# Value rows of an expert layer: a dense weight matrix for every pair of tiles, or gathered rows for five of nine tiles

## The chip, the cores and the metric

The kernel runs on one core of one Trainium2 chip. The metric is the device time of one execution in microseconds. A trace of one execution, taken by the hardware profiler, is read beside it.

## What is computed

One step of a one-layer encoder for 1024 prompt tokens and 64 sample tokens, all in float32: modulation, a projection, stick-breaking attention and pooling, an output projection, and then the expert layer, which is all that the change touches. For each token h, with 8 heads:

```python
q = (hb @ w_query).reshape(PEER_BLOCK, PEER_HEADS, 2, KEY_HALF)
s1, s2 = scores of both halves of q against 128 keys each
v1, i1 = lax.top_k(s1, 16)
v2, i2 = lax.top_k(s2, 16)
best, sel = lax.top_k(all 256 sums v1 + v2, 16)
idx = i1 * 128 + i2 at sel          # one of 16384 experts
gate = jax.nn.softmax(best, axis=-1)
ug = jnp.take(u_tab, idx, axis=0)
vg = jnp.take(v_tab, idx, axis=0)
act = jax.nn.gelu(einsum('td,thkd->thk', hb, ug))
out = einsum('thk,thkd->td', gate * act, vg)
```

Each token picks 8 x 16 = 128 experts. Every expert has a row of 1024 numbers (4 KB) in u_tab and one in v_tab. The output is normalised, scaled and added to the input.

## The kernel before, in words

The tokens are nine tiles: tiles 0 to 7 with 128 prompt tokens each, tile 8 with the 64 sample tokens. The expert layer is the function `experts` (from L1151). It begins while TensorE still computes the queries and scores (L1402, L1416), which go to memory (`s_d`) and come back a head at a time (`s_t`).

Units and slots. A unit is one head of one tile. `search(u)` (L1662) on VectorE finds the 16 experts of each token with the maximum, index and replace instructions (L1649 to L1659), makes the index list from one-hot rows (L1677, L1683, L1691) and asks ScalarE for the exponentials of the gates. A slot is one expert number for the 128 tokens of a tile: there are 1024 slots for the prompt tiles, and 64 for the sample tile, whose tokens lie twice on the partitions. For each slot POOL issues an indirect gather (`gather`, L1346) of 128 rows of u_tab, one per token, into a ring of `URING` = 7 buffers `urow`, and VectorE multiplies it with the token's h in PSUM and sums (`products`, L1743). ScalarE makes the gelu of a unit's 16 sums, VectorE the weights. VectorE's own order is written out: products of unit u, search of unit u + 2, weights of u.

Value rows. They are not gathered for the prompt tiles. For a pair of tiles (PAIRS = 4) the kernel builds the dense matrix of weights, 16384 experts x 256 tokens, which fills two large tiles `low` (`w_q_sb`) and `high`, and multiplies it with all of v_tab. The build: TensorE transposes the picks and weights (L1441, L1445), ScalarE copies them (`iT`, `wT`, L1528, L1531). Then in 64 groups of four tokens two one-hot sets are made, one of them times the weight (VectorE L1723 and L1729; for each second group POOL makes the weighted set, L1358), TensorE multiplies them to the 128 x 128 matrix of a token (L1458), and ScalarE copies the group out (`dense_out`, L1523). `build_step` ties two groups to one slot: the first 32 slots after a pair's last slot carry the build. In POOL's queue the gather of such a slot stands ahead of the four one-hot instructions of the step (`hot`, L1349). Then 128 chunks of v_tab, 512 KB each, come through a ring of `VRING` = 3 buffers by SyncE's queue (`chunk`, L1315), with four matmuls of 128 x 512 for each (L1470), into `ps_y`. `norm` (L1546) and `finish` close a tile and use SyncE's queue for its input and output.

Sample tile. After its 64 slots of u_tab POOL gathers 64 times from v_tab with the same index list, and VectorE adds them up (`sample_rows`, L1786, L1789).

Everything that stands in a queue or an engine's stream waits in order. POOL's stream above all: a gather waits until its ring buffer is free, and whatever stands behind it waits too.

## Time and profile before

| | |
|---|---|
| runs, us | 4389.11, 4393.34, 4401.25; median 4393.34 |
| profiled execution, us | 4387.85, its span 4386.1 |
| TensorE busy | 3383.6 us, 77% |
| VectorE busy | 2665.4 us, 61% |
| POOL busy | 1647.4 us, 38% |
| ScalarE busy | 778.8 us, 18% |
| moved | 999.53 MB, mean 228 GB/s |
| mean granted TensorE clock | 0.844 |

The page divides the span in 40 slices of 110 us. The digits are tenths of busy time, the line of the clock tenths of the full 2.4 GHz. Slices 0 to 7 are the layers ahead of the experts; the first product of an expert row stands at 944.8 us. Everything behind that is the stage of the change.

### The profile page before, as it was taken

The numbers are of one execution on the slowest core, as the hardware profiler recorded it, in microseconds if no ns is written. First come the engines' busy times: TensorE is split into PE (matmuls) and PEld (weight loads), VectorE is DVE, ScalarE is ACT, GpSimd is POOL, SyncE is SP. The second block draws the span as 40 slices with busy tenths as digits, with TensorE's granted clock in tenths as the row PEclk, the third lists the DMA queues.
The fourth block names the chain that finished last, engine by engine and source line by source line (L and its number), as shares of the span: only waits on it lengthen the run. The fifth ranks groups of instructions, "written<-read, shape, count | busy, mean of one in ns | idle before, by whom it ended". The sixth has DMA issues, their size and how long they took to land.

```text
span 4386.1 us, 32413 instructions
## 1 busy us (share of the span) xinstructions
PE 3383.6 (77%) x9628; PEld 1753.1 (40%) x9628; DVE 2665.4 (61%) x6655; ACT 778.8 (18%) x1629; POOL 1647.4 (38%) x1711
## 2 busy tenths in 40 slices
PE   8998899689710448999644999954699994469998
PEld 2454555245510444443344444433443443344443
DVE  2113553459999447888754888865588886576300
ACT  1004673212211111000121110012101002220000
POOL 0001201224544654444456444445644444555100
PEclk9999999789755558999755999975699995669999
DMA  9104103348887227999722999952399993249743
GB/s 351 54 18 126 36 0 134 117 170 331 311 301 264 67 67 301 385 395 399 271 80 72 382 395 395 392 192 74 135 396 391 389 390 118 78 163 401 284 153 134
DMA packets 312547, 999.53 MB, mean 228 GB/s; under 512 B 46032, under 2 KB 69328, under 8 KB 310190
## 3 DMA queue, kind: packets, MB, share of 16 engines
q0 software_dynamic: 166048, 604.09, 36.8%
q1 hardware_dynamic: 131540, 372.84, 23.0%
q10 hardware_dynamic: 14784, 20.57, 1.4%
q8 instruction: 73, 1.20, 0.1%
q14 instruction: 102, 0.84, 0.1%
HBM read 965.80 MB, written 31.31 MB: 227 GB/s over the span
## 4 chain that ended last, share of the span: by engine, by line
DMA 24%; DVE 21%; PE 19%; POOL 12%; issue 5%; ACT 0%; SPq 0%; ACTq 0%
DMA urow<-in_u_tab,place 20%; PE ps_y L1470 9%; POOL urow L1346 6%; DVE urow L1743 6%; POOL hot L1358 5%; PE ps_y L1402 5%; PE ps_dense L1458 5%; DMA vrow<-in_v_tab 2%; DVE hot L1729 2%; DMA urow<-in_u_tab,place_s 1%; DVE const L1653 1%; DVE hot L1723 1%; DVE onehot L1677 1%; DVE picks L1691 1%; DVE i L1659 1%
## 5 line engine op out<-in xcount | busy, mean ns | idle before, releaser
L1743 DVE CUSTOM_DVE_ANT_0 urow<-urow,ps_h 128x1024 f32<-128x1024 f32 x1088 | 1290.0, 1219 | 740.8 <-DMA urow<-in_u_tab,place 621.2
L1346 POOL DMA_INDIRECT urow<-in_u_tab,place x1024 | 967.7, 945 | 1126.0 <-DVE dots L1743 881.3
L1470 PE MATMUL ps_y<-vrow,w_q_sb 128*128 128x512 f32 x2048 | 915.2, 603 | 30.5 <-DMA vrow<-in_v_tab 26.1
L1470 PE MATMUL ps_y<-vrow,high 128*128 128x512 f32 x2048 | 902.4, 598 | 19.1 <-DMA vrow<-in_v_tab 17.8
L1458 PE MATMUL ps_dense<-hot 128*128 128x128 f32 x2048 | 474.0, 415 | 540.5 <-DVE hot L1729 474.7
L1458 PEld LDWEIGHTS ps_dense<-hot 128*128 128x128 f32 x2048 | 425.3, 312 | 589.6 <-DVE hot L1729 500.6
L1358 POOL TENSOR_SCALAR hot<-const,iT,wT 128x128 f32<-128x128 f32 x512 | 456.1, 895 | 484.1 <-PE ps_dense L1458 400.2
L1470 PEld LDWEIGHTS ps_y<-vrow,w_q_sb 128*128 128x128 f32 x2048 | 380.8, 191 | 562.9 <-issue 407.6
L1470 PEld LDWEIGHTS ps_y<-vrow,high 128*128 128x128 f32 x2048 | 381.3, 190 | 539.8 <-issue 425.6
L1402 PE MATMUL ps_y<-high,w_q_sb 128*128 128x512 f32 (+1 forms) x768 | 280.7, 535 | 53.1 <-ACT high L1586 51.6
L1516 ACT ACTIVATE gelu<-dots 128x16 f32<-128x16 f32 (+1 forms) x72 | 15.5, 215 | 1325.4 <-DVE dots L1743 1325.2
L1523 ACT ACTIVATE w_q_sb<-ps_dense 128x256 f32<-128x256 f32 x256 | 98.0, 383 | 804.6 <-PE ps_dense L1458 804.6
L1402 PEld LDWEIGHTS ps_y<-high,w_q_sb 128*128 128x128 f32 x768 | 147.8, 230 | 176.7 <-issue 121.4
L532 PE MATMUL ps_z<-hT,w_in_sb 128*128 128x512 f32 (+1 forms) x576 | 189.7, 489 | 4.6 <-DVE hT L450 4.6
L1441 PE MATMUL ps_dense<-const,picks 128*128 128x128 f32 x16 | 4.5, 434 | 232.9 <-DVE wts L1762 232.9
L1723 DVE TENSOR_TENSOR hot<-const,iT 128x512 f32<-128x512 f32 x256 | 176.1, 688 | 5.8 <-ACT wT L1531 3.6
L1766 DVE TENSOR_SCALAR msq<-msq 128x1 f32<-128x1 f32 (+1 forms) x9 | 1.3, 148 | 249.9 <-ACT rs L1536 249.9
L1729 DVE TENSOR_SCALAR hot<-const,iT,wT 128x128 f32<-128x128 f32 x512 | 143.1, 352 | 0.0
L1079 POOL TENSOR_TENSOR xo<-xo,ot 128x1024 f32<-128x1024 f32 (+1 forms) x9 | 21.1, 2343 | 310.7 <-DVE ot L1043 310.7
L532 PEld LDWEIGHTS ps_z<-hT,w_in_sb 128*128 128x128 f32 x576 | 94.8, 192 | 96.0 <-issue 88.1
L627 POOL MEMSET kTs<- 128x384 f32 x1 | 0.4, 418 | 322.1 <-POOLq L346 322.1
L826 DVE SCALAR_TENSOR_TENSOR spt<-ps_s,lt 128x512 f32<-128x512 f32 (+3 forms) x108 | 56.8, 526 | 97.9 <-ACT lt L782 95.1
(203 smaller groups left out, 3144.0 us busy)
## 6 DMA issues: line engine op xcount, KB each, us to landing
vrow<-in_v_tab SPq DMA_DIRECT2D x512, 512.0 KB, 6.8
ada<-in_w_ada SPq DMA_DIRECT2D x12, 2048.0 KB, 14.4
urow<-in_u_tab,place POOLq DMA_INDIRECT x1024, 8.5
w_in_sb<-in_w_in SPq DMA_DIRECT2D x8, 1024.0 KB, 18.0
w_q_sb<-in_w_query SPq DMA_DIRECT2D x8, 1024.0 KB, 15.1
s_d<-high SPq DMA_DIRECT2D x32, 256.0 KB, 6.6
s_t<-s_d ACTq DMA_DIRECT2D x64, 128.0 KB, 6.5
x<-in_x_p ACTq DMA_DIRECT2D x8, 512.0 KB, 6.5
```

The source lines that it names most:

```text
L532: last = nc.tensor.matmul(z[:, 0:n], w_in[:, k, w0:w0 + P], hT[:, k, c0:c0 + n], start=(k == 0), stop=(k == KC - 1))
L826: op = nc.vector.scalar_tensor_tensor(out=spt[m % NS][:, c], in0=ps_z[m % NZ][:, c], scalar=0.0, in1=lt[m % NS][:, c], op0=ALU.max, op1=AL ...
L1346: nc.gpsimd.indirect_dma_start(uring[q % URING][:, :], None, A[table][:, :], bass.IndirectOffsetOnAxis(ap=places, axis=0)).then_inc(u_full ...
L1358: last = nc.gpsimd.tensor_scalar(p2[g % 2][:, t, :], iota, iT[:, 0, col:col + 1], wT[:, col:col + 1], ALU.is_equal, ALU.mult)
L1402: last = nc.tensor.matmul(ps_y[1][:, 512 * side:512 * side + n], w_q[:, k, (2 * h + side) * P:(2 * h + side + 1) * P], h2T[:, k, c0:c0 + n ...
L1458: last = nc.tensor.matmul(ps_b[g % 2][:, t * P:(t + 1) * P], p1[g % 2][:, t, :], p2[g % 2][:, t, :], start=True, stop=True, skip_group_che ...
L1470: last = nc.tensor.matmul(ps_y[t][:, 512 * half:512 * (half + 1)], dense[c // 64][:, c % 64, t * P:(t + 1) * P], vring[j % VRING][:, 512 * ...
L1523: last = nc.scalar.activation(dense[half][:, :, 4 * j:4 * j + 4], src, ACT.Copy)
L1653: own.add(nc.vector.match_replace(rep, v[:, 0:8], src, LOWEST))
L1723: last = nc.vector.tensor_tensor(p1[g % 2][:, :, :], iota[:, None, :].broadcast_to([P, 4, P]), iT[:, 1, 4 * jj:4 * jj + 4, None].broadcast ...
L1729: last = nc.vector.tensor_scalar(p2[g % 2][:, t, :], iota, iT[:, 0, col:col + 1], wT[:, col:col + 1], ALU.is_equal, ALU.mult)
L1743: nc.vector.tensor_tensor_reduce(out=row[:, :], in0=row[:, :], in1=ps_h[:, :], scale=1.0, scalar=0.0, op0=ALU.mult, op1=ALU.add, accum_out ...
```

## The change

Only tiles 1, 2 and 4, 5 get a dense matrix. The table `JOBS` names seven jobs: rows of tile 0, dense for 1 and 2, rows of 3, dense for 4 and 5, rows of 6, of 7, of 8. In a row job each token's 128 value rows are gathered onto the 128 partitions (`gather_v`), one indirect transfer of 512 KB per token, through the same ring of three buffers `vrow` as the chunks. TensorE multiplies them with a stationary tile of 32 columns, of which one holds the token's weights and the others zeros (`zrow`), so that the sum falls on one row of 32 output partitions; tokens k and k + 1 go to different groups of 32 columns (`rows_job`), and they are processed in pairs: the wait is for both. POOL sets the weights into `zrow` every 16 tokens. `ROWS_AT` says behind which slot of u_tab a token's gather stands: for job 0 from slot 138 one in 1.92 slots, for job 2 from slot 640 and job 4 from slot 1026 one per slot, for the other jobs behind all slots. The sample tile is such a job too, with 64 tokens in two column groups; its sums on VectorE go.

`URING` is 5 instead of 7. In the build VectorE makes both one-hot sets of a group in one instruction, ScalarE puts the weight on one of them (`hot_weights`), and POOL has no part in it. The search runs for two units at a time and is cut into pieces, two of which stand behind each product; gates, gelu and weights are made once per tile.

```diff
-URING = 7
+URING = 5
 VRING = 3
-LA = 2
-PAIRS = NT // 2
...
+GROUPS = 64
+ZCOLS = 16
+JOBS = (("rows", (0,)), ("dense", (1, 2)), ("rows", (3,)), ("dense", (4, 5)), ("rows", (6,)), ("rows", (7,)),
+        ("rows", (8,)))
+ROWS_AT = {0: (138, 64, 123), 2: (640, 1, 1), 4: (1026, 1, 1), 5: (2000, 1, 1), 6: (3000, 1, 1)}
+FINISH_AT = {0: 402, 1: 634, 2: 644, 3: 784, 4: 1022, 5: 1030}
+COPIES_AT = {0: 129, 1: 385, 2: 632, 3: 769, 4: 1018}
...
+def job_items(jb):
+    return tile_rows(JOBS[jb][1][0]) if JOBS[jb][0] == "rows" else NCH
...
+def items_behind(q):
+    found = []
+    for jb, (start, num, den) in ROWS_AT.items():
+        n = job_items(jb)
+        found += [(jb, k) for k in range(n) if start + k * den // num == q]
+    return found
...
+def build_behind(q):
+    for jb, (kind, tiles) in enumerate(JOBS):
+        if kind == "dense" and 0 <= q - SLOTS * (tiles[1] + 1) - 2 < BUILD_STEPS:
+            return jb, q - SLOTS * (tiles[1] + 1) - 2
+    return None
...
+            for jb, (kind, tiles) in enumerate(JOBS):
+                if kind == "rows":
+                    finish_to(tiles[0])
+                    continue
...
-            def hot(m, j):
-                g = m * GROUPS + 2 * j + 1
-                if j == 0:
-                    pool.wait_ge(it_read, 2 * (m + 1))
-                if g >= 2:
-                    pool.wait_ge(b_done, g - 1)
-                for t in range(4):
-                    col = 4 * (g - m * GROUPS) + t
-                    last = nc.gpsimd.tensor_scalar(p2[g % 2][:, t, :], iota, iT[:, 0, col:col + 1],
-                                                   wT[:, col:col + 1], ALU.is_equal, ALU.mult)
-                last.then_inc(hot_pool, 1)
...
-            for k in range(SLOTS // 2):
-                gather("v_tab", NSLOT + k, idx0[:, k:k + 1])
...
+            def gather_v(jb, k):
+                i, t = first_item(jb) + k, JOBS[jb][1][0]
+                quads = 2 if t == NT else 4
+                if k == 0:
+                    pool.wait_ge(it_read, reads_before(jb + 1))
+                if k % ZCOLS == 0:
+                    if i:
+                        pool.wait_ge(v_used, first_item(jb) if k < 2 * ZCOLS else i - ZCOLS)
+                    per = ZCOLS // quads
+                    e = k % (2 * ZCOLS)
+                    to = zrow[:, 0:32 * 32].rearrange("p (e m) -> p e m", m=32)[:, e:e + ZCOLS, 31]
+                    src = wT[:, 0:tile_rows(t)].rearrange("p (g j) -> p j g", g=quads)
+                    nc.gpsimd.tensor_copy(to.rearrange("p (j g) -> p j g", g=quads),
+                                          src[:, k // quads:k // quads + per, :]).then_inc(z_set, 1)
+                if i >= VRING:
+                    pool.wait_ge(v_used, i - VRING + 1)
+                tau = 32 * (k % quads) + k // quads
+                nc.gpsimd.indirect_dma_start(vring[i % VRING][:, :], None, A["v_tab"][:, :],
+                                             bass.IndirectOffsetOnAxis(ap=idxT[:, tau:tau + 1], axis=0))\
+                    .then_inc(v_full["rows"][i % VRING], 16)
+            for q in range(NSLOT):
+                gather_u(q)
+                for jb, k in items_behind(q):
+                    gather_v(jb, k)
+            for jb, (start, num, den) in ROWS_AT.items():
+                for k in range(job_items(jb)):
+                    if start + k * den // num >= NSLOT:
+                        gather_v(jb, k)
...
+            def rows_job(jb):
+                t = JOBS[jb][1][0]
+                n = tile_rows(t)
+                quads = 2 if t == NT else 4
+                if t >= 2:
+                    pe.wait_ge(y_done, t - 1)
+                zbase = 1 + sum(job_items(i) // ZCOLS for i in range(jb) if JOBS[i][0] == "rows")
+                for k in range(0, n, 2):
+                    if k % ZCOLS == 0:
+                        pe.wait_ge(z_set, zbase + k // ZCOLS + 1)
+                    for kk in (k, k + 1):
+                        i = first_item(jb) + kk
+                        pe.wait_ge(v_full[kinds[i]][i % VRING], taken(i))
+                    for half in range(2):
+                        for kk in (k, k + 1):
+                            i, j, cg, e = first_item(jb) + kk, kk // quads, kk % quads, kk % (2 * ZCOLS)
+                            last = nc.tensor.matmul(ps_y[t % 2][32 * cg:32 * cg + 32, 512 * half:512 * (half + 1)],
+                                                    zrow[:, 32 * e + 31 - j:32 * e + 63 - j],
+                                                    vring[i % VRING][:, 512 * half:512 * (half + 1)],
+                                                    start=(j == 0), stop=(j == 31), skip_group_check=True)
+                            if half:
+                                last.then_inc(v_used, 1)
...
+            def hot_weights(jb, j):
+                g = GROUPS * dense_number(jb) + j
+                act.wait_ge(hot_dve, g + 1)
+                for t in range(4):
+                    last = nc.scalar.activation(hots[g % 2][:, 0, t, :], hots[g % 2][:, 0, t, :], ACT.Copy,
+                                                scale=wT[:, 4 * j + t:4 * j + t + 1])
+                last.then_inc(hot_act, 1)
...
+            def build(jb, j):
+                for jj in (2 * j, 2 * j + 1):
+                    hot_weights(jb, jj)
+                    if jj:
+                        dense_out(jb, jj - 1)
...
+                    nc.vector.tensor_tensor(hots[g % 2][:, :, :, :], iota[:, None, None, :].broadcast_to([P, 2, 4, P]),
+                                            iT[:, :, 4 * jj:4 * jj + 4, None].broadcast_to([P, 2, 4, P]),
+                                            ALU.is_equal).then_inc(hot_dve, 1)
...
+            def gates(t):
+                g = gate
+                nc.vector.tensor_tensor(g[:, :, :], best[:, :, :], best[:, :, 0:1].broadcast_to([P, PH, TOPK]),
+                                        ALU.subtract).then_inc(gate_ask, 1)
...
+                more = search(b + 1) if 2 * b + 2 < UNITS else iter(())
+                gating = gates(t) if h == 6 else iter(())
+                per = 3 if t == NT else 2 if b % 2 else 1
+                for q in range(slots(2 * b), slots(2 * b + 2)):
+                    product(q)
+                    next(gating, None)
+                    for _ in range(3 if t == NT else 2):
+                        next(more, None)
+                    if q >= SLOTS and (q - SLOTS * t) == 2:
+                        weights(t - 1)
+                    if build_behind(q):
+                        hot(*build_behind(q))
```

In these orders a name like `urow<-in_u_tab,place` is output and inputs, `[waits ...]` the semaphores that the instruction waits for, `x15` a repeat. First, POOL where a build begins, before:

```order
L1346 DMA urow<-in_u_tab,place 128x1024 [waits u_used] x15
L1346 DMA urow<-in_u_tab,place 128x1024 [waits u_used,idx_ready]
L1358 TENSOR_SCALAR hot_1<-const,iT,wT 128x128 [waits it_read]
L1358 TENSOR_SCALAR hot_1<-const,iT,wT 128x128 x3
L1346 DMA urow<-in_u_tab,place 128x1024 [waits u_used]
L1358 TENSOR_SCALAR hot_1<-const,iT,wT 128x128 [waits b_done]
L1358 TENSOR_SCALAR hot_1<-const,iT,wT 128x128 x3
```

Nothing like it is left there; the build's slots are plain gathers now. POOL where job 0 begins, now:

```order
L1408 DMA urow<-in_u_tab,place 128x1024 [waits u_used] x10
L1424 COPY zrow<-wT 128x16 [waits it_read]
L1429 DMA vrow<-in_v_tab,idxT 128x1024
L1408 DMA urow<-in_u_tab,place 128x1024 [waits u_used]
L1429 DMA vrow<-in_v_tab,idxT 128x1024
L1408 DMA urow<-in_u_tab,place 128x1024 [waits u_used] x2
L1429 DMA vrow<-in_v_tab,idxT 128x1024
L1408 DMA urow<-in_u_tab,place 128x1024 [waits u_used] x2
```

Between the gathers for slots (L1408) stand those of value rows (L1429), and from the fourth on each waits for the ring of three.

POOL behind the last slots, before and then now:

```order
L1346 DMA urow<-in_u_tab,place_s 128x1024 [waits u_used,idx_ready]
L1346 DMA urow<-in_u_tab,place_s 128x1024 [waits u_used] x7
L1346 DMA urow<-in_u_tab,place_s 128x1024 [waits u_used,idx_ready]
L1346 DMA urow<-in_u_tab,place_s 128x1024 [waits u_used] x7
L1346 DMA urow<-in_v_tab,place_s 128x1024 [waits u_used] x64
```

```order
L1408 DMA urow<-in_u_tab,place_s 128x1024 [waits u_used]
L1429 DMA vrow<-in_v_tab,idxT 128x1024 [waits v_used]
L1408 DMA urow<-in_u_tab,place_s 128x1024 [waits u_used]
L1429 DMA vrow<-in_v_tab,idxT 128x1024 [waits v_used] x3
L1424 COPY zrow<-wT 128x16 [waits v_used]
L1429 DMA vrow<-in_v_tab,idxT 128x1024 [waits v_used] x16
L1424 COPY zrow<-wT 128x16 [waits v_used]
```

Before, 64 gathers of value rows followed, which waited for the ring of the expert rows. Now the end is gathers that wait for `v_used`, 16 to each copy of weights: behind the last slot stand 66 of tile 6, 128 of tile 7 and 64 of tile 8.

TensorE at the end of the first build, before, and at the start of job 0, now:

```order
L1458 MATMUL ps_dense<-hot_1 128x128 [waits b_read,hot_pool,hot_dve]
L1458 MATMUL ps_dense<-hot_1 128x128 x3
L1470 MATMUL ps_y<-vrow,w_q_sb 128x512 [waits v_full0,b_read]
L1470 MATMUL ps_y<-vrow,w_q_sb 128x512 x3
L1470 MATMUL ps_y<-vrow,w_q_sb 128x512 [waits v_full1]
L1470 MATMUL ps_y<-vrow,w_q_sb 128x512 x3
```

```order
L1516 MATMUL ps_dense<-const,picks 128x128 [waits s_read4,w_ready]
L1517 MATMUL ps_dense<-const,wts 128x128
L1542 MATMUL ps_y<-vrow,zrow 32x512 [waits v_rows_full1,v_rows_full0,z_set]
L1542 MATMUL ps_y<-vrow,zrow 32x512 x3
L1542 MATMUL ps_y<-vrow,zrow 32x512 [waits v_rows_full0,v_rows_full2]
L1542 MATMUL ps_y<-vrow,zrow 32x512 x3
L1542 MATMUL ps_y<-vrow,zrow 32x512 [waits v_rows_full2,v_rows_full1]
```

A chunk had four matmuls to one wait. A pair of tokens has four to one wait, which is for two buffers, of 32 output rows each.

## Rows read from the trace of the kernel before

**Rows 1.** The page: busy tenths, clock and transfers, 40 slices of 110 us
```profile
PE   8998899689710448999644999954699994469998
...
PEclk9999999789755558999755999975699995669999
DMA  9104103348887227999722999952399993249743
```

**Rows 2.** Stretches, L1743 alone: start:end length, VectorE busy (records), clock, transfers
```profile
945.00:1188.00 243.00, 150.66 (x257) 0.88 0.84 315
...
1680.00:2163.00 483.00, 266.17 (x449) 0.98 0.99 386
```

**Rows 3.** Stretches, all engines: a build, the product behind it, the last product
```profile
core 0: us, PE busy (x) PEld busy (x) DVE busy (x) ACT busy (x) POOL busy (x), PEclk, DMA share, GB/s
...
1421.00:1680.00 259.00, 126.61 (x524) 110.34 (x525) 129.68 (x337) 50.27 (x139) 152.64 (x166) 0.55 0.24 71
1680.00:2115.00 435.00, 423.03 (x953) 175.34 (x952) 352.58 (x891) 36.98 (x50) 192.68 (x206) 1.00 1.00 393
...
3911.00:4364.00 453.00, 446.29 (x1023) 192.40 (x1024) 150.80 (x245) 15.54 (x23) 99.80 (x95) 0.99 0.71 259
```

**Rows 4.** Timeline, a build step: start us, us, instruction, [idle before it]
```profile
1643.61 3.13 POOL L1358 TENSOR_SCALAR hot<-const,iT,wT 128x128 f32<-128x128 f32 x4 [1.08 <-PE ps_dense L1458]
1643.82 0.38 ACT L1523 ACTIVATE high<-ps_dense 128x256 f32<-128x256 f32 x1
1645.80 1.22 DVE L1743 CUSTOM_DVE_ANT_0 urow<-urow,ps_h 128x1024 f32<-128x1024 f32 x1 [6.50 <-DMA urow<-in_u_tab,place]
1646.91 1.02 POOL L1346 DMA_INDIRECT urow<-in_u_tab,place  x1 [0.17 <-issue]
...
1646.94 0.69 DVE L1723 TENSOR_TENSOR hot<-const,iT 128x512 f32<-128x512 f32 x1
...
1648.71 3.79 PE L1458 MATMUL ps_dense<-hot 128*128 128x128 f32 x16 [5.21 <-DVE hot L1729]
```

**Rows 5.** Timeline of VectorE alone, one unit of 16 slots
```profile
1276.09 1.22 DVE L1743 CUSTOM_DVE_ANT_0 urow<-urow,ps_h 128x1024 f32<-128x1024 f32 x1
...
1277.24 1.22 DVE L1743 CUSTOM_DVE_ANT_0 urow<-urow,ps_h 128x1024 f32<-128x1024 f32 x1
...
1304.81 1.22 DVE L1743 CUSTOM_DVE_ANT_0 urow<-urow,ps_h 128x1024 f32<-128x1024 f32 x1
```

**Rows 6.** Gathers of expert rows during a build, L1346, 1425 to 1670 us
```profile
L1346 POOL DMA_INDIRECT urow<-in_u_tab,place x31: 1010/1021/1023, 1427.7 to 1662.2; - x31
...
DMA to landing us min/median/max: 4.1/4.3/4.6
```

**Rows 7.** Transfers, 1300 to 1400 us: count, median us to landing
```profile
urow<-in_u_tab,place POOLq DMA_INDIRECT x54, 6.3
```

**Rows 8.** Transfers, 1900 to 2100 us, beside the dense product
```profile
urow<-in_u_tab,place POOLq DMA_INDIRECT x94, 11.3
```

**Rows 9.** Timelines of weight loads (PEld) and of TensorE, 512 columns
```profile
1675.89 0.33 PEld L1470 LDWEIGHTS ps_y<-vrow,w_q_sb 128*128 128x128 f32 x1 [0.52 <-issue]
1676.74 0.33 PEld L1470 LDWEIGHTS ps_y<-vrow,w_q_sb 128*128 128x128 f32 x1 [0.52 <-issue]
...
1684.01 0.19 PEld L1470 LDWEIGHTS ps_y<-vrow,w_q_sb 128*128 128x128 f32 x1 [0.24 <-issue]
1684.44 0.19 PEld L1470 LDWEIGHTS ps_y<-vrow,w_q_sb 128*128 128x128 f32 x1 [0.24 <-issue]
...
977.74 7.56 PE L1402 MATMUL ps_y<-high,w_q_sb 128*128 128x512 f32 x10 [13.97 <-ACT high L1586]
```

**Rows 10.** Two and 128 stationary columns: L320, L1470, ns least/median/most
```profile
L320 PE MATMUL ps_mod<-ada,silu x192: 591/592/1061, 14.2 to 107.6; 128*2 128x512 f32 x192
...
L1470 PE MATMUL ps_y<-vrow,high x2048: 592/592/1057, 1911.2 to 4364.4; 128*128 128x512 f32 x187
```

**Rows 11.** Timeline, the last tile's norm; the span ends at 4386.1
```profile
4375.38 1.02 ACT L1546 ACTIVATE xb<-ps_y 128x1024 f32<-128x1024 f32 x1 [6.14 <-DMA out_y_p<-xb]
```

More of the change, by code:

```diff
@@ L1136, in slots, with unit_of, tile_rows, first_item @@
     return u * TOPK if u <= NT * PH else NQ + (u - NT * PH) * (TOPK // 2)
[L1139 to L1148 removed]
+def unit_of(q):
+    return q // TOPK if q < NQ else NT * PH + (q - NQ) // (TOPK // 2)
+def tile_rows(t):
+    return DEC if t == NT else P
+def job_items(jb):
+    return tile_rows(JOBS[jb][1][0]) if JOBS[jb][0] == "rows" else NCH
+def first_item(jb):
+    return sum(job_items(i) for i in range(jb))
+def job_of(t):
+    return next(i for i, (kind, tiles) in enumerate(JOBS) if t in tiles)
+def dense_number(jb):
+    return sum(kind == "dense" for kind, tiles in JOBS[:jb])
+def reads_before(jb):
+    return sum(4 if tiles == (NT,) else 2 for kind, tiles in JOBS[:jb])
+def items_behind(q):
[9 more added lines that the diff above has]
+    return None
+def finish_behind(q):
+    return [n for n, at in FINISH_AT.items() if at == q]
 def experts(nc, A, S):
@@ new lines, in search @@
+                own.add(nc.vector.tensor_tensor(by, by, i16f[:, :, :, :].rearrange("p s u c -> p (s u) c")[:, :, None, :]
+                                                .broadcast_to([P, 4, TOPK, TOPK]), ALU.mult))
+                yield
+                own.wait()
+                mine = slice(TOPK * h, TOPK * (h + 2))
+                if t == NT:
+                    found = selijf[:, :].rearrange("p (s k) -> p s k", s=2)
+                else:
+                    found = picks[t % 4][:, :, mine]
@@ new lines, in weights @@
+            def weights(t):
+                dve.wait_ge(gelu_done, t + 1)
+                if t >= 3:
+                    dve.wait_ge(it_done, job_of(t - 3) + 1)
+                if t == NT:
+                    for half in range(2):
+                        r = slice(DEC * half, DEC * (half + 1))
+                        of = gate[r, :, :].rearrange("p h (k s) -> p h k s", s=2)[:, :, :, half]
+                        a = dots[t % 2][r, 0:HALF].rearrange("p (h k) -> p h k", h=PH)
+                        for twice in range(2):
+                            to = wts[t % 3][r, HALF * twice:HALF * (twice + 1)].rearrange("p (h k) -> p h k", h=PH)
+                            own.add(nc.vector.tensor_tensor(to, of, a, ALU.mult))
@@ L1809, in _ @@
             dve.wait_ge(iota_set, 1)
-            search(0)
-            search(1)
-            for u in range(UNITS):
-                products(u)
-                if u + LA < UNITS:
-                    search(u + LA)
-                weights(u)
-            sample_rows()
-            tail()
-            finish(NT - 2)
-            finish(NT - 1)
+            for _ in search(0):
+                pass
+            for b in range(UNITS // 2):
+                t, h = divmod(2 * b, PH)
+                more = search(b + 1) if 2 * b + 2 < UNITS else iter(())
[8 more added lines that the diff above has]
+                        weights(t - 1)
+                    if build_behind(q):
+                        hot(*build_behind(q))
+                    for n in finish_behind(q):
+                        finish(n)
+                for _ in more:
+                    pass
+            weights(NT)
+            dve.wait_ge(tail_in, 48)
+            r = slice(0, DEC)
+            own.link(nc.vector.tensor_tensor(uring[1][r, :], uring[1][r, :], uring[2][r, :], ALU.mult))
+            for n in range(6, NT + 1):
+                finish(n)
 def constants():
```

586 lines of the change are left out of this document (289 added, 297 removed).

## Prediction

> **What bounds the kernel now.** I began with the page [rows 1]: the first quarter is another matter (the change does not touch it), and from slice 9 on one picture returns four times: a stretch with the transfers at 9 and TensorE at 9, then one where TensorE is at 4, the clock at 5 and the transfers at 2 to 4. Next I counted the products of the expert rows, one per slot, in each stretch [rows 2] (two records per product, so 449 records are 224 slots). A pair of tiles is 32 slots in the build of the dense matrix, 259 us, and 224 slots beside the product with it, 483 us: 742 us a pair. The last pair closes with another build and 453 us of product, most of it without slots beside it [rows 3].
>
> The two stretches have different limits. Beside the dense product the transfers carry 393 GB/s and TensorE is busy 423 of 435 us [rows 3]; 483 / 224 = 2.16 us a slot is what the transfers leave for the expert rows. In the build nothing is full: the clock is at 0.55, transfers at 0.24. The timeline [rows 4] shows why: POOL issues one gather, then builds half of the one-hot rows, which wait for TensorE; VectorE waits 6.50 us for that gather, because it could not be issued earlier. It is a loop through one gather, 8 us for one slot.
>
> **What the change does to the slots.** POOL's one-hot work goes, so gathers run ahead of VectorE in the build. VectorE now makes both one-hot sets of a group in one instruction of 1024 columns, and ScalarE weights one with four 128-column copies. Per step of two groups VectorE has a product at 1.15 us (distance of two starts, [rows 5]), two one-hot instructions at about 1.2 (twice the 0.69 of a 512-column one, less the fixed part, [rows 4]) and 0.5 of search: 4.1, taken as 4.2. ScalarE has eight copies at some 0.2 and four of 0.38 [rows 4], some 3.1 us, beside it. A build of 32 steps costs 134 us in place of 259; if the two engines take turns badly, 5.5 a step, 176 us.
>
> Search in pairs: one unit of 16 slots takes 28.7 us now (1276.09 to 1304.81, [rows 5]), 1.80 a slot, of which 16 x 1.15 = 18.3 are products. For two units the 128-column parts stay 5.7 us and those on 256 columns 4.7, while the one-hot, its product with the indices and their sum go once over 1024 columns (3.7), plus 1.6 of small ones: 15.7 us for 32 slots, and 1.65 a slot in all. Gates per tile take four small instructions out of each unit. I write 1.85 a slot at the start, where score stores share the transfers (1.90 now, 128 slots in 243 us, [rows 2]). Beside the dense product the gain is covered: 2.16 stays, set by the transfers. The ring of five instead of seven buffers covers landing, product and wake, 6.3 + 1.2 + 0.3 = 7.8 us [rows 7], at 1.56 us a slot: nothing while VectorE needs 1.65. Beside the dense product a gather lands after 11.3 us [rows 8], with up to seven queued; with five it may cost up to 0.35 us on each of 430 slots, 150 us at worst, and I take 0.
>
> **What the change adds: 576 gathers of value rows.** Tiles 0, 3, 6 and 7 have 128 tokens and the last tile 64. They go in pairs through a ring of three buffers, and this is what decides. Call the pair (k, k+1). TensorE starts it when k+1 has landed. The gather of k+1 uses the buffer of k-2, the first of the pair before. So one pair follows another at: TensorE's time to the end of the first token of a pair, wake of POOL, landing, start. A gather alone on the queue lands 4.3 us after its start on POOL [rows 6]; a wake costs 0.3 at most (0.17 there, [rows 4]), a start 0.05. TensorE's part I have to bound. A record of a 512-column matmul takes 0.43 us at the full clock and 0.855 at half of it (distances of starts, [rows 9]), and each float32 matmul is two records. Nothing of before writes 32 output columns. The nearest row is the matmul with two stationary columns, 592 ns, no less than with 128 [rows 10]: narrow weights save nothing. If the two tokens' column groups work at once, the first is done after four records' time, if not, after six. I take four, since the pair shares neither stationary columns nor output partitions. As clock I take the 0.55 that the build got for bursts of 3.8 us with 5 us between (3.79 and 5.21, [rows 3, 4]); here bursts are of that length with 4 us between. That is 4 x 0.43 / 0.55 = 3.13, 0.16 until the last result is out (592 ns less the 430 of the distance), 0.3, 4.3 and 0.05: **7.95 us a pair**. With 5.8 gathers to a pair in job 0 landing is later (6.3 us at 54 gathers in 100 us, [rows 7]; POOL pauses before the one that counts), so 8.5 there.
>
> POOL takes its queue in order. While it waits for the value ring, the gathers for the slots stand behind it, and VectorE behind those. So slots placed beside value rows run at the pairs' pace, not at their own.
>
> **The sum**, from the first product at 945 us. Slot 138 at 1200. Job 0: 64 pairs x 8.5 = 544, slot 382 at 1744. Four slots, transposes and copies 15, build 134: slot 418 at 1893. To slot 632: 214 x 2.16 = 462, 2355 (the dense product, 128 x 8 x 0.43 = 440 us, is hidden under it). Eight slots and two tiles' finish 24: 2379. Job 2: 64 x 7.95 = 509, 2888. 10 + 134: 3032. 216 x 2.16 = 467: 3499. 24: 3523. Now tile 6 (62 tokens beside the last slots, 66 behind), tile 7 and the last tile: 160 pairs x 7.95 = 1272, 4795; of these 129 pairs, over 1000 us, stand behind the last slot with VectorE idle. Two changes of job 18, and norm, finish and store of one tile 12 [rows 11]: 4825, against a span of 4386.1. Around the span lie 1.8 us, and the profiled execution is 5.5 us under the median (4387.85 against 4393.34): **4835 us**. Two pairs of tiles at 742 us and 125 us in each remaining build are given up; the row jobs bring 2325 us, with only 434 slots inside, which took some 2 us each before.
>
> The Trainium skill bears on the overlap. TensorE: Matmul & The Clock Gate, Part 3 on packing, gives 2.38 times for three column groups of 32 at 512 columns. An estimate from that page for two groups is 1.6 times instead of 2, which would make the pair 8.75 us and the sum 5065; no row here shows it. The page DMA: Bandwidth & Descriptors, anatomy of one DMA, fits 2.0 us plus bytes over 436e3, an estimate of 3.2 us for 512 KB and a sum near 4520. The row [rows 6] has 4.3 with POOL's own 1.0 in it, and the row decides.
>
> **Rivals.**
> Serial column groups: six records before the first token is done, 6 x 0.43 / 0.55 = 4.7, a pair of 9.5, 288 x 1.55 = 446 more: 5280. For it: every row of this trace shows matmuls one behind another. Against it: none of them had separate columns. 0.16.
> Full clock: bursts this close keep the clock up, 1.72 instead of 3.13, a pair of 6.55; job 0 is then held by transfers (5.84 gathers of 0.524 MB at 393 GB/s, 7.8 us). 224 x 1.4 + 64 x 0.7 = 359 less: 4475. Against it: after 13.97 us without work ten records took 7.56 us in place of 4.3, and the first ones behind a build started 0.855 apart again [rows 9]. 0.09.
> Faster than before: **a 32-column matmul costs a fraction of a 128-column one**, in the row jobs alone. Then a pair is landing and little else: at 0.65 us of TensorE 5.5 us, job 0 at the transfers' 7.8; 45 + 224 x 2.45 = 594 less, 4240. It decides from a pair of 6.0 us, 1.2 us of TensorE. For it: value rows then no longer need 440 us of TensorE per pair of tiles. Against it: the row of two stationary columns [rows 10]. 0.12.
> In between, no change that shows: a pair of about 6.1 us. 0.03. The forecast with its own bounds (half clock throughout, 3.44 instead of 3.13, +89; build +42 each; ring +150; on the other side a clock of 0.7, 2.46, -190, and slots -40) runs from 4600 to 5160 and has 0.60.
>
> **How the numbers follow.** A measurement of this kernel can tell 0.3%, 13 us. Slower holds the forecast, the serial and the full-clock case: 0.85. Same 0.03, faster 0.12. The range goes from 4430, under the full-clock case, to 5250, which leaves out the faster and equal cases and some of the serial one, 0.20 in all.
>
> **What would show it.** In the changed profile: value gathers landing after 4.2 to 4.6 us in the tail, a start of a pair each 8 us, the clock at 0.5 to 0.6 there, VectorE idle for over 1000 us at the end; builds of 130 to 180 us; slots beside the dense product at 2.1 to 2.3 us. I am wrong if pairs come each 6 us or less, if two or more pairs are under way at once, or if the slots beside value rows keep 2 us.

## The result, and the profile after

The changed kernel takes 4952.05 us, median of 4 runs (4937.26 to 4957.57); the kernel before took 4391.23 beside it. The ratio is 1.1268, 95% interval 1.1236 to 1.13. The profiled execution has a span of 4955.7 us. The page, in 40 slices of 124 us:

```profile
PE   8998996896334346999744445899954444444444
...
PEclk9999997996565557999865656999976666666666
DMA  8104023298999983999877774799977544434333
```

What returned four times in [rows 1] returns twice. The last nine slices are new: TensorE at 4, clock at 6, transfers at 3 to 5, nothing at full use. Next, the stretches: the start to slot 138, job 0, a build, the product behind it, job 2, the second product, and what stands behind the last slot (slots are counted by the products of L1920, in order).

```profile
core 0: us, PE busy (x) PEld busy (x) DVE busy (x) ACT busy (x) POOL busy (x), PEclk, DMA share, GB/s
945.00:1236.00 291.00, 233.43 (x866) 143.05 (x866) 223.28 (x542) 43.39 (x91) 133.32 (x139) 0.83 0.81 282
1236.00:1815.00 579.00, 223.57 (x504) 40.49 (x504) 403.49 (x922) 5.90 (x8) 350.72 (x377) 0.60 0.94 339
1825.00:1980.00 155.00, 96.38 (x505) 83.09 (x506) 129.70 (x195) 116.82 (x384) 39.75 (x33) 0.75 0.42 135
1980.00:2420.00 440.00, 427.74 (x976) 180.62 (x974) 355.82 (x832) 7.21 (x15) 207.89 (x214) 0.99 1.01 398
2463.00:2990.00 527.00, 226.45 (x506) 41.05 (x508) 218.46 (x496) 9.07 (x14) 243.21 (x265) 0.60 0.77 261
3151.00:3598.00 447.00, 430.98 (x985) 182.67 (x985) 359.82 (x847) 7.27 (x16) 208.84 (x216) 0.99 1.01 395
3881.00:4935.00 1054.00, 458.99 (x1034) 83.39 (x1036) 9.57 (x19) 9.60 (x19) 243.79 (x273) 0.62 0.41 131
```

The build costs 155 us instead of 259, and the product behind it runs like that of [rows 3]. The last line is the loss: 1054 us in which VectorE works for 9.57 and the transfers run at 131 GB/s. One pair out of it:

```profile
4402.84 0.94 POOL L1429 DMA_INDIRECT vrow<-in_v_tab,idxT  x1 [0.30 <-issue]
...
4405.74 3.63 PE L1542 MATMUL ps_y<-vrow,zrow 128*32 128x512 f32 x8 [4.39 <-DMA vrow<-in_v_tab,idxT]
4406.56 0.22 PEld L1542 LDWEIGHTS ps_y<-vrow,zrow 128*32 128x32 f32 x2 [0.64 <-issue]
4407.41 0.22 PEld L1542 LDWEIGHTS ps_y<-vrow,zrow 128*32 128x32 f32 x2 [0.64 <-issue]
...
4409.60 0.94 POOL L1429 DMA_INDIRECT vrow<-in_v_tab,idxT  x1 [5.83 <-PE ps_y L1542]
...
4414.03 3.63 PE L1542 MATMUL ps_y<-vrow,zrow 128*32 128x512 f32 x8 [4.67 <-DMA vrow<-in_v_tab,idxT]
```

Read it as the loop that the prediction drew: TensorE 3.63 us, 0.23 to the gather at 4409.60 (4405.74 + 3.63 + 0.23), 4.43 from that gather to the next pair at 4414.03; together 8.29. Over the tail as a whole the medians are 8.14 for a pair and 4.31 from the gather to the next pair. Eight records go in 3.63 us, two weight loads at a time, 0.85 us apart: the two column groups work side by side, at half clock. The waits of the tail, 3885 to 4935 us, say it once more, each engine waiting for the other in turn (total us, times, longest):

```profile
POOL vrow L1429 <- PE ps_y L1542: 744.7, 125, 8.1
PE ps_y L1542 <- DMA vrow<-in_v_tab,idxT: 584.2, 127, 8.6
```

### The profile page after: what moved, and what is told of

The parts are those of the page before. It is cut to its first block, busy times and chain, and to the rows that moved or that the text cites. A ratio compares the mean times of both kernels' runs of the same rounds, so it can differ in the third digit from the quotient of the medians.

```text
span 4955.7 us, 29235 instructions
## 1 busy us (share of the span) xinstructions
PE 3212.0 (65%) x8858; PEld 1296.0 (26%) x8858; DVE 2320.0 (47%) x5193; ACT 653.4 (13%) x1639; POOL 1701.2 (34%) x1748
## 4 chain that ended last, share of the span: by engine, by line
PE 39%; DMA 33%; DVE 4%; issue 4%; ACT 2%; POOL 2%; SPq 0%; ACTq 0%; POOLq 0%; DVEq 0%
DMA vrow<-in_v_tab,idxT 24%; PE ps_y L1542 19%; PE ps_y L1571 12%; DMA vrow<-in_v_tab 7%; PE ps_y L1472 5%; PE ps_dense L1559 2%; DVE hots L1906 2%; ACT hots L1654 1%; DVE urow L1920 1%; DMA urow<-in_u_tab,place 1%; POOL urow L1408 1%; PE ps_dense L1486 1%; POOL vrow L1429 1%; DMA s_d<-high 0%; DMA high<-in_keysT 0%
## 5 line engine op out<-in xcount | busy, mean ns | idle before, releaser
L1542 PE MATMUL ps_y<-vrow,zrow 128*32 128x512 f32 x2304 | 1026.5, 1042 | 1435.9 <-DMA vrow<-in_v_tab,idxT 1427.2
L1920 DVE CUSTOM_DVE_ANT_0 urow<-urow,ps_h 128x1024 f32<-128x1024 f32 x1088 | 1320.1, 1217 | 801.9 <-DMA urow<-in_u_tab,place 670.2
L1408 POOL DMA_INDIRECT urow<-in_u_tab,place x1024 | 1000.5, 977 | 1115.9 <-DVE dots L1920 891.7
L1429 POOL DMA_INDIRECT vrow<-in_v_tab,idxT x576 | 541.9, 941 | 1311.0 <-PE ps_y L1542 1209.2
L1542 PEld LDWEIGHTS ps_y<-vrow,zrow 128*32 128x32 f32 x2304 | 185.4, 158 | 2270.1 <-issue 2252.3
L1571 PE MATMUL ps_y<-vrow,w_q_sb 128*128 128x512 f32 x1024 | 453.7, 601 | 15.6 <-DMA vrow<-in_v_tab 13.8
L1571 PE MATMUL ps_y<-vrow,high 128*128 128x512 f32 x1024 | 450.3, 598 | 12.8 <-DMA vrow<-in_v_tab 12.3
L1472 PE MATMUL ps_y<-high,w_q_sb 128*128 128x512 f32 (+1 forms) x768 | 274.1, 525 | 14.4 <-ACT high L1729 12.9
L1559 PE MATMUL ps_dense<-hots 128*128 128x128 f32 x1024 | 195.8, 354 | 115.4 <-ACT hots L1654 114.9
L1571 PEld LDWEIGHTS ps_y<-vrow,w_q_sb 128*128 128x128 f32 x1024 | 190.3, 191 | 277.9 <-issue 197.0
L1571 PEld LDWEIGHTS ps_y<-vrow,high 128*128 128x128 f32 x1024 | 188.9, 190 | 273.9 <-issue 197.4
L1559 PEld LDWEIGHTS ps_dense<-hots 128*128 128x128 f32 x1024 | 169.8, 252 | 141.6 <-ACT hots L1654 133.6
L1654 ACT ACTIVATE hots<-hots,wT 128x128 f32<-128x128 f32 x512 | 163.0, 391 | 63.3 <-DVE hots L1906 63.2
```

Source lines behind the costliest of these rows:

```text
L1408: nc.gpsimd.indirect_dma_start(uring[q % URING][:, :], None, A["u_tab"][:, :], bass.IndirectOffsetOnAxis(ap=places, axis=0)).then_inc(u_fu ...
L1429: nc.gpsimd.indirect_dma_start(vring[i % VRING][:, :], None, A["v_tab"][:, :], bass.IndirectOffsetOnAxis(ap=idxT[:, tau:tau + 1], axis=0))\
L1472: last = nc.tensor.matmul(ps_y[1][:, 512 * side:512 * side + n], w_q[:, k, (2 * h + side) * P:(2 * h + side + 1) * P], h2T[:, k, c0:c0 + n ...
L1542: last = nc.tensor.matmul(ps_y[t % 2][32 * cg:32 * cg + 32, 512 * half:512 * (half + 1)], zrow[:, 32 * e + 31 - j:32 * e + 63 - j], vring[ ...
L1559: last = nc.tensor.matmul(ps_b[g % 2][:, t * P:(t + 1) * P], hots[g % 2][:, 1, t, :], hots[g % 2][:, 0, t, :], start=True, stop=True, skip ...
L1571: last = nc.tensor.matmul(ps_y[t % 2][:, 512 * half:512 * (half + 1)], dense[c // 64][:, c % 64, m * P:(m + 1) * P], vring[i % VRING][:, 5 ...
```

## The sum against the trace

The first row is a time from the start of the span, the others are lengths in us between the starts of products, up to the last two rows; the whole is 131 us over the predicted span of 4825.

| stretch | predicted | measured | difference |
|---|---|---|---|
| to slot 138 | 1200 | 1236.1 | +36 |
| job 0, to slot 382 | 544 (8.5 a pair) | 579.1 (9.05) | +35 |
| copies and build, to 418 | 149 | 164.7 | +16 |
| slots to 632 | 462 | 440.2 | -22 |
| two finishes, to 640 | 24 | 43.3 | +19 |
| job 2, to 768 | 509 (7.95) | 527.3 (8.24) | +18 |
| build, to 802 | 144 | 161.0 | +17 |
| slots to 1018 | 467 | 446.4 | -21 |
| finishes, to 1026 | 24 | 38.9 | +15 |
| 160 pairs, to the last gather | 1272 (7.95) | 1299.6 (8.1) | +28 |
| the end | 30 | 19.1 | -11 |

The last two rows belong together (1302 predicted, 1318.7 measured): the prediction has the two changes of job in the last one, and the measured 1299.6 us contain them, while the last pair's landing and matmuls stand in the measured 19.1.

Two of the others can be read from waits. The start: the first product stands at 936.8 us, 8 earlier than before, but the second only at 975.6, as VectorE waits for scores between them. The view is the waits of VectorE, 936 to 1240 us (total, times, longest):

```profile
DVE v L1792 <- DMA s_t<-s_d: 42.6, 2, 37.0
```

And slots 632 to 640: the finish of tile 1 is due at slot 634 while TensorE still works on the dense product (its last matmul of it ends at 2448 us), so ScalarE's part of the finish comes late and VectorE waits for it (2420 to 2466 us):

```profile
DVE msq L1929 <- ACT rs L1685: 27.3, 1, 27.3
```

## Experiments

The theory is the prediction's: a pair is paced by its own landing through a ring of three buffers, with TensorE at half clock and both column groups at work. Rivals: TensorE or its clock alone, the transfers, or another part of the change. The first four kernels change one part each; the first also moves the zeros of the stationary columns into the one-hot buffers, to find memory for the fourth buffer.

### One more buffer

```diff
-VRING = 3
+VRING = 4
...
-        zrow = sb("zrow", [P, 33 * 32])
-        hots = [sb(f"hots{i}", [P, 2, 4, P]) for i in range(2)]
+        hot_all = sb("hots", [P, 2 * 8 * P])
+        zrow = hot_all[:, 0:33 * 32]
```

> The change with four buffers of value rows instead of three, and five of U rows (the zeros for the stationary columns lie in the one-hot buffers, so that memory is found for it). Theory (a pair is paced by its own landing: two matmul columns 3.63 us + 0.23 + 4.43 landing = 8.3, because a pair takes two of three buffers, so that no gather of the next pair's second token can start before this pair is done): with four buffers two pairs alternate, a pair costs (3.63 + 0.23 + about 5.7) / 2 = 4.8 us in the last row job, 5.5 to 6.5 beside the search of job 2, and job 0, with the DMA engines at 0.94, hardly changes (8 to 9). The tail from slot 1087 on falls from 1054 to about 620 us, the whole to 4220 to 4400 us. Rival 1 (TensorE's half clock or its matmuls are the bound): 8.25 a pair stays, 4950. Rival 2 (the DMA engines are the bound everywhere): landing grows with the number in flight, from 4.4 to 8, and the pair stays at about 8, 4950.

Measured: 4288.06 us, ratio 0.976 (0.974 to 0.9781). A pair costs 5.2 to 5.3 us in the last jobs, 6.3 in job 2, 7.7 in job 0. The rivals fall. The timeline of its tail:

```profile
3790.75 5.51 PE L1548 MATMUL ps_y<-vrow,hots 128*32 128x512 f32 x16 [5.19 <-DMA vrow<-in_v_tab,idxT]
...
3794.62 0.94 POOL L1435 DMA_INDIRECT vrow<-in_v_tab,idxT  x1 [5.70 <-PE ps_y L1548]
...
3795.86 0.94 POOL L1435 DMA_INDIRECT vrow<-in_v_tab,idxT  x1 [0.30 <-issue]
3797.10 0.94 POOL L1435 DMA_INDIRECT vrow<-in_v_tab,idxT  x1 [0.30 <-issue]
3798.35 0.94 POOL L1435 DMA_INDIRECT vrow<-in_v_tab,idxT  x1 [0.31 <-issue]
...
3801.31 5.64 PE L1548 MATMUL ps_y<-vrow,hots 128*32 128x512 f32 x16 [5.05 <-DMA vrow<-in_v_tab,idxT]
```

Two pairs fall into step: four gathers in a row, then 16 records, every 10.56 us. The clock rises inside the 16 records (5.51 us where half clock throughout would be over 6.8). One landing and one wake are paid for two pairs instead of for each; that is the larger part of the gain, the clock is the rest. Job 0 at 7.7 is what the prediction had called the transfers' own limit (7.8).

### Wait per token

```diff
-                    for half in range(2):
-                        for kk in (k, k + 1):
...
+                        pe.wait_ge(v_full[kinds[i]][i % VRING], taken(i))
+                        for half in range(2):
```

> The row matmuls of a token are issued when its own value rows are there, not when those of its pair are: token k's eight blocks, then those of token k+1, in the other column group. Three buffers as before. Theory (landing paces it): a buffer's cycle is landing 4.43 + 0.2 + its matmuls 3.4 to 3.6 = 8.2 us, and three are in the cycle, so a token costs 2.7 us if neighbours overlap on the array and 3.4 if they don't: a pair 5.5 to 7.0 instead of 8.25, the tail 1054 down to 700 to 900 us, the whole 4350 to 4750 us. Rival (the two column groups must be interleaved instruction by instruction to overlap at all, and TensorE is the bound): a pair 7.3 + 1 or more, no better than 4950.

Measured: 4201.45 us, ratio 0.9566 (0.955 to 0.9582): better than the theory's range, at 4.9 us a pair. The stretch 3600 to 4150 us of it, and two tokens of it:

```profile
3600.00:4150.00 550.00, 418.25 (x888) 79.83 (x887) 6.41 (x12) 9.35 (x18) 210.34 (x235) 0.98 0.71 215
```
```profile
3700.58 1.90 PE L1540 MATMUL ps_y<-vrow,zrow 128*32 128x512 f32 x4 [0.44 <-DMA vrow<-in_v_tab,idxT]
...
3702.71 1.90 PE L1540 MATMUL ps_y<-vrow,zrow 128*32 128x512 f32 x4 [0.22 <-DMA vrow<-in_v_tab,idxT]
```

The clock is 0.98 where it was 0.62. Spread over time, the same matmuls keep it: four records in 1.90 us, gaps of 0.2 to 1.0 us in place of 4.4. The arithmetic holds with full clock put in: (landing 5.1 + 1.9 + 0.3) / 3 buffers x 2 = 4.9. So this edit gave back two things at once, the third buffer and the clock; the next one parts them.

### Keep TensorE at work

```diff
+                    for _ in range(4):
+                        nc.tensor.matmul(ps_b[1][:, 0:512], ident, g2[:, 0:512], start=True, stop=True,
+                                         skip_group_check=True)
```

> After each pair's matmuls of a row job four matmuls of 128 rows x 512 columns into a bank that nobody reads: they run while TensorE would wait for the next landing, to keep the granted clock up. Theory (the half clock costs 3.63 - 1.9 us of each pair, the rest is landing): a pair 6.6 to 7.0 us in the tail at a granted clock near 1, the whole about 4950 - 1.5 x 288 = 4520 to 4650 us. Rival 1 (the clock doesn't rise, or the matmuls' pace isn't set by it): the pair stays at 8.25 or grows, as the extra work at half clock lasts 4 x 1.7 = 6.8 us, longer than the wait: 10.5 a pair, 5600. Rival 2: the landing takes up what the matmuls give back, 4950.

Measured: 4643.84 us, ratio 1.057 (1.0552 to 1.0587). The pair, from one start of its matmuls to the next:

```profile
4148.55 1.91 PE L1542 MATMUL ps_y<-vrow,zrow 128*32 128x512 f32 x8 [1.01 <-DMA vrow<-in_v_tab,idxT]
...
4150.39 3.70 PE L1549 MATMUL ps_dense<-g,const 128*128 128x512 f32 x8
...
4155.14 1.91 PE L1542 MATMUL ps_y<-vrow,zrow 128*32 128x512 f32 x8 [1.06 <-DMA vrow<-in_v_tab,idxT]
```

6.59 us a pair at a clock of 0.98; the prediction's full-clock rival had computed 6.55. More work made the kernel 308 us faster, and it is still slower than before: the clock is a part of the loss, and the landing that every pair waits for the larger one (with full clock the pair is 6.6, with token waits as well 4.9; in the whole time 308 us and then 442).

### Both tokens in one column group

```diff
-                tau = 32 * (k % quads) + k // quads
+                tau = 32 * (k // 2 % quads) + k // (2 * quads) * 2 + k % 2
...
-                            i, j, cg, e = first_item(jb) + kk, kk // quads, kk % quads, kk % (2 * ZCOLS)
+                            i, j, cg, e = first_item(jb) + kk, kk // (2 * quads) * 2 + kk % 2, kk // 2 % quads, kk % (2 * ZCOLS)
```

> Both tokens of a pair in the same column group (the next pair in the next group), everything else as in the change. Theory (the two groups of a pair run side by side, 8 matmuls in the time of 4): the pair's matmuls take 8 distances instead of 4, at half clock 7 us instead of 3.63, but the first buffer comes free after 6 of them: a pair about 9.9 us, the whole about 4950 + 1.6 x 288 = 5400 us. Rival (column groups don't overlap, the matmuls were serial at full clock all along): no change, 4950.

Measured: 5306.59 us, ratio 1.2078 (1.2057 to 1.2098). Its tail:

```profile
4810.17 6.41 PE L1542 MATMUL ps_y<-vrow,zrow 128*32 128x512 f32 x8 [3.64 <-DMA vrow<-in_v_tab,idxT]
4811.00 0.18 PEld L1542 LDWEIGHTS ps_y<-vrow,zrow 128*32 128x32 f32 x1 [0.68 <-issue]
...
4815.74 0.94 POOL L1429 DMA_INDIRECT vrow<-in_v_tab,idxT  x1 [7.66 <-PE ps_y L1542]
```

One weight load at a time, eight distances in place of four, and the gather only 5.57 us after the start (six distances of 0.855, 0.2 until the last result is out, and the wake). In job 2 a pair takes 9.5 us (64 in 608); my 9.9 and 5400 were too high, as some records ran at full clock (the granted clock of the tail is 0.72, it was 0.62). The serial rival's pair of 9.5 and its sum of 5280 are this kernel; that two column groups run side by side is thereby shown.

### Hold the second search

```diff
-                    for _ in range(3 if t == NT else 2):
+                    for _ in range(0 if q < 16 else 3 if t == NT else 2):
```

> The change, with VectorE's search of the second pair of units begun after 16 slots of the first pair instead of at once (it then has the scores of unit 3 there, and the 32 slots of the first two units run meanwhile). Theory (the 37 us that VectorE waits for the scores of units 2 and 3 in front of slot 2 are what the first row job's start lost against the sum): slot 138 at 1200 to 1210 instead of 1236, the whole 25 to 37 us less, 4915 to 4930. Rival (the gathers at 6 us each and the DMA engines set the pace of these slots, and the wait is only made up for elsewhere): slot 138 at 1225 or later, the whole within 10 us of 4952.

Measured: 4967.57 us beside 4395.2, ratio 1.1305 (1.1283 to 1.1328). No gain: slot 138 starts 300 us after slot 0, as it did (299; before the change it was 255). The waits of VectorE, 936 to 1240 us:

```profile
DVE v L1792 <- DMA s_t<-s_d: 37.4, 4, 14.4
```

One wait of 37.0 us became several of at most 14.4, of nearly the same sum. My theory fell: moving the search does not remove the wait. What remains is an explanation that is argued and not shown. A search over two units needs the scores of the later one, and each unit's scores come with one query step, some 31 us apart (before, loads of scores were issued at 1030, 1061 and 1093 us, for one unit each; with the change at 1025, 1088 and 1141, for two). Slot 128 stands at 1218.7 in place of 1187.5, 31.2 us later: one query step. That is an agreement of sizes; a search of single units in the changed kernel was not run. A second term is not ruled out: in the same stretch VectorE also waits 26.0 us for gathers of expert rows, 8.2 before, and the ring has five buffers instead of seven.

### Dense for all eight tiles

```diff
-JOBS = (("rows", (0,)), ("dense", (1, 2)), ("rows", (3,)), ("dense", (4, 5)), ("rows", (6,)), ("rows", (7,)),
-        ("rows", (8,)))
+JOBS = (("dense", (0, 1)), ("dense", (2, 3)), ("dense", (4, 5)), ("dense", (6, 7)), ("rows", (8,)))
```

> Tiles 0 and 1, 2 and 3, 4 and 5, 6 and 7 each by a dense job, rows only for tile 8; the rest of the change stays (search in pairs, gates per tile, one-hots of a matrix by VectorE, their weights and the copies out by ScalarE). Theory (the loss lies in the pairs of gathered value rows): four builds of 155 us in place of 259, 4391 - 4 x 104 = 3975, and 32 pairs of value rows at 8.2 behind the last slot, 262: about 4235 us, 4150 to 4300. Rival (the loss lies in the search, gates or builds of the change): 4391 or more.

Measured: 4225.66 us, ratio 0.961 (0.9591 to 0.9628), where 4235 was expected. The parts of the change that are not rows of the prompt tiles (one-hots on VectorE and ScalarE, search in pairs, gates per tile, a ring of five, the sample tile's sums on TensorE) are together worth having: they gain 170 us on the kernel before (4395.2 beside it), and the rows of four prompt tiles take 726 away again.

### Both row edits together, and which jobs should be rows

```diff
-VRING = 3
+VRING = 4
```

with the token waits of above and the zeros in the one-hot buffers:

> The change with both: value rows waited for token by token, and four buffers for them (five for U). Theory: the landing no longer sets the pace, TensorE does (1.9 us a token at full clock and 0.2 to the next: 4.2 a pair), in job 0 and beside the search the DMA engines. The tail 637 to about 540 us, job 2 from 5.64 to 5.2 a pair, the whole 4040 to 4130 us. Rival (the DMA engines or their queue are the bound already at 4.9 a pair): within 30 us of 4201.

Measured: 4019.84 us, ratio 0.9145 (0.9129 to 0.9162), 3.8 us a pair in the last jobs at landings of 5.3, 5.2 in job 2 at landings of 8.0. That is under my range and under the 4.2 that I had called TensorE's own pace. The next is the dense version with the same row edits for tile 8, and with the search held as above:

> Dense jobs for tiles 0 to 7, rows for tile 8 with token-by-token waits, four buffers of value rows and five of U, and the search of the second pair of units held for 16 slots. Theory: from dense_all's 4235, 32 pairs at 4.5 instead of 8.2 are 118 less, the start 30 less, and the fifth U buffer some us: about 4080 us, 4000 to 4130, which says whether any tile is better done by rows. Rival (rows beside the search are cheap, since both wait for DMA, and this version has none): slower than the kernel of two row changes alone, by 50 us or more.

Measured: 4112.7 us, ratio 0.9359 (0.9338 to 0.9379). The rival holds here: it is 93 us slower than the kernel with rows for tiles 0, 3, 6 and 7. (The held search alone gained nothing, 4968 against 4952, so it is not what makes the difference.) With the two edits the division of the work that the change made is better than dense for all eight tiles; without them it cost 726 us over it (4952 against 4226).

### Five buffers for value rows, four for U

```diff
-URING = 5
-VRING = 3
+URING = 4
+VRING = 5
```

(with the token waits)

> As the kernel with token-by-token waits and four buffers of value rows and five of U, but five and four. Theory (in the tail the landing still sets the pace: 3.8 a pair is (1.9 + 0.2 + 5.3) / 4 x 2): 2 x 7.4 / 5 = 3.0 us a pair, no better than the 2.6 that two transfers of 512 KB need; the tail 3.8 down to 3.1 over 190 pairs is 110 to 140 us less, 3880 to 3910, minus what the smaller U ring costs the slots (0 to 60 us). Rival (TensorE's own 1.9 us a token is the bound, since two column groups only run side by side when their matmuls alternate): the pair stays at 3.8 and the whole is at 4020 or above.

Measured: 4022.01 us, ratio 0.9157 (0.9137 to 0.9177), no change against four and five. The tail did shorten, 3.8 to 3.3 us a pair, slot 1087 to the end 524 to 456 us, so TensorE was not the bound of the kernel with four and five, as I had written of it. But the slots paid it back: 477 us in place of 450 from slot 418 to 632, 480 in place of 461 from 802 to 1018, 17 more in job 0. My sum of 3880 to 3910 had at most 60 us for this; it is all of the gain. Two things were changed at once, and neither was run alone. The trace speaks for the small ring of U rows: beside the dense product VectorE waits 114 us for expert rows instead of 85, although these land sooner (7.1 us instead of 8.7), and the transfers fall from 397 to 374 GB/s. The prediction had put the ring's price there at 0 for five buffers, and 440 us for these slots in the changed kernel agrees; with a fourth buffer for value rows and still five for U it was already 447 to 450.

### No dense job

```diff
+JOBS = tuple(("rows", (t,)) for t in range(9))
+ROWS_AT = {**{t: (SLOTS * (t + 1) + 14, 8, 7) for t in range(7)}, 7: (1038, 1, 1), 8: (3000, 1, 1)}
...
-        vring = [sb(f"vrow{i}", [P, D]) for i in range(VRING)]
+        vring = [high[:, D * i:D * (i + 1)] for i in range(VRING)]
```

with ten buffers for value rows, eight for U rows:

> No dense job at all: each of the nine tiles gathers its value rows, eight rows in the time of seven slots of the next tile, ten buffers for value rows and eight for U rows (they lie where the dense matrix was), waits per pair as in the change. Theory (with enough buffers the DMA engines are the bound): 1056 gathers of value rows and 1088 of U rows at 1.3 us each are 2790 us from slot 138 on, less what lies before it and plus 110 for the slow slots of the start, so 3700 to 3900 us: faster than every version with a dense job. Rival (value rows beside the slots cost more than a dense job, as the landings grow with the number in flight, 8 us at four in flight): 4000 us or more.

Measured: 3961.25 us, ratio 0.9021 (0.9002 to 0.904), the fastest of all; my range ended at 3900. The stretch from 1300 to 3800 us, and its transfers from 1600 to 3700 (count, us to landing):

```profile
1300.00:3800.00 2500.00, 1268.27 (x3830) 260.93 (x3828) 1586.14 (x3681) 55.87 (x95) 1789.11 (x1938) 0.78 1.02 402
```
```profile
high<-in_v_tab,idxT POOLq DMA_INDIRECT x786, 15.9
urow<-in_u_tab,place POOLq DMA_INDIRECT x741, 15.8
```

A tile takes 338.1 us (slots 256 to 384), 256 gathers at 1.32 us: 0.524 MB each, 397 of the 402 GB/s that all transfers reach. No engine is over 0.72 busy. The landing of 15.9 us costs nothing, as eighteen buffers cover it. The kernel is now bound by bytes, and the two sorts of gathers alone, 2144 of them, need 2830 us.

## Why the prediction was right, and where its sizes were off

The measured 4952 is 117 us over the predicted 4835, in the range, and the mechanism is the predicted one. That the number came so near is in part luck: eight rows of the table came out longer, by 184 us together, three shorter, by 54, and the total shows only the difference. (Its own last step is 3 us off: 4825 + 1.8 + 5.5 is 4832.)

- **The pair.** The loop was drawn right and its terms add up as measured. The matmul term was mis-sized: a clock of 0.55 was taken from bursts in the build, 3.13 us for four records, while nearly all records here stood at half clock (0.855 apart; median 1061 ns, the shortest 630), which the prediction had as its bound: 8.25 there, 8.1 to 8.2 measured. That is most of the +28 in the tail and the +18 in job 2. The landing was right: of the two gathers issued 1.25 us apart, the first, which the next pair hangs on, lands after 4.2 us (median), the second after 5.2. In job 0 the pair took 9.05 for 8.5; half clock is 0.3 of it. Value rows landed there after 6.0 us, less than the 6.3 of [rows 7], but with slots' gathers between; the rest was not separated.
- **Slots beside value rows.** They ran at the pairs' pace, as forecast: in job 2 128 slots took 527 us, 4.1 each.
- **Column groups.** Four records for eight was chosen with no row to show it. The trace and the kernel with one group show it. The Trainium skill, TensorE: Matmul & The Clock Gate, Part 3 on packing, has 2.38 times for three groups, and the prediction's estimate from it for two was 1.6; here it is 2 (two records in each distance of 0.855 us with two groups, one with one group), and the measurement decides.
- **Narrow weights.** That 32 columns save nothing over 128 held: 592 ns a record at full clock (token waits, median) and 1061 at half, as in [rows 10].
- **Slots beside the dense product.** 2.06 a slot for 2.16, with 398 GB/s; the ring of five cost nothing there that shows.
- **Build.** 155 us for 134; the bound for engines taking turns was 176. The prediction laid VectorE's, ScalarE's and TensorE's parts wholly beside each other. The timeline of one group:

```profile
1854.50 1.23 DVE L1906 TENSOR_TENSOR hots<-const,iT 128x1024 f32<-128x1024 f32 x1 [0.74 <-PE ps_dense L1559]
...
1855.76 1.28 ACT L1654 ACTIVATE hots<-hots,wT 128x128 f32<-128x128 f32 x4 [0.16 <-DVE hots L1906]
...
1857.09 1.16 PE L1559 MATMUL ps_dense<-hots 128*128 128x128 f32 x8 [0.81 <-ACT hots L1654]
```

  One-hots 1.23 us, their weights 1.28, the matmuls 1.16, one waiting for the other, and only two one-hot buffers to overlap them; VectorE waits for TensorE 15.0 us in a build. ScalarE's copies took 0.32 us each where the prediction had some 0.2, so that ScalarE is busy 117 us of a build, 3.7 a step instead of 3.1. What the rest of the 21 us is was not separated.
- **Start and finishes.** The prediction had no wait in the start, and VectorE waits 42.6 us for scores there: it costed the search in pairs by VectorE's work and not by what the search waits for. That this is the +36 is argued from sizes and not shown; 26.0 us of waits for gathers stand beside it. The +19 before slot 640 is a finish that waits for TensorE (27.3 us), and the +15 before slot 1026 has the same wait (19.9); both were counted as VectorE's work alone.
- **What the change was worth without rows.** The prediction gave no number for this; dense for all eight tiles came at 4226, where 4235 was expected from the sizes of the changed kernel's trace.

## What to carry to other kernels

In a loop of gather, wait, multiply, count how many buffers are in flight while the engine waits: a wait for two tokens in a ring of three makes it a ring of one pair, and each term of the loop adds. Before one engine's work is made cheaper, look at what the other terms of its loop are; here the changed kernel needed less of TensorE (3212 us busy for 3384) and of VectorE (2320 for 2665) and lost to 4.4 us of landing, again and again. Where work is merged into larger pieces (two units to a search), ask when the latest of its inputs is there, not only what it costs.

## What the runs showed of the hardware

- A gather of 512 KB landed later the more of them could be under way. In the tail of the changed kernel, two issued 1.25 us apart and then none, the first landed 4.2 us after its issue began (POOL's 0.94 in it), the second after 5.2. In the tails with four buffers for value rows the median was 5.3 to 5.4, with five 5.8, and in the kernel with eighteen buffers 15.9, at 397 GB/s of gathers. The Trainium skill, DMA: Bandwidth & Descriptors, anatomy of one DMA, would give 3.2 us as an estimate for one; the first gather's 4.2 less POOL's 0.94 comes to about the same.
- With 4.4 to 4.8 us without work between bursts of 3.63 us, nearly all matmuls ran at half clock (median 1061 ns); with gaps of 0.2 to 1.0 us between bursts of 1.90, the granted clock was 0.98. Matmuls whose result nobody reads, put into the gaps, gave the same 0.98 and a kernel 308 us faster. Where bursts of 16 records came every 10.56 us, the clock rose inside the burst (5.51 us in place of over 6.8).
- Matmuls in two different groups of 32 output columns, given alternately, overlapped fully in pairs for float32 (eight records in 3.63 us, half clock; in one group each stands 0.855 us behind the last); a token's four records alone took 1.90 us at full clock, no less than a pair's eight (1.91).
